# A two-layer hybrid attention trunk on eight cores: squares, norm powers and final scalings moved, and one rotation table computed a slab later

**Profiler page.** One profiled execution on the slowest core, in us unless ns is written; L12 is line 12 of the kernel. 1 busy time (PEld: TensorE's weight loads), 2 busy tenths in 40 slices (PEclk: granted clock), 3 DMA queues, 4 the chain that ended last, 5 costly groups with the idle time before them and its releaser, 6 DMA issues.

```text
span 2002.6 us, 36671 instructions; the slowest of 8 cores (1987.4 to 2002.6 us)
## 1 busy us (share of the span) xinstructions
PE 1896.1 (95%) x14267; PEld 1039.5 (52%) x14532; DVE 1255.6 (63%) x2725; ACT 1225.6 (61%) x2333; POOL 168.8 (8%) x416
## 2 busy tenths in 40 slices
PE   4899999999999999999999999999999999999996
PEld 2355565655556564444445555555555556555453
DVE  3676656457665545576776766654676655377868
ACT  2457485855748577666535466576555757676664
POOL 5000000000000000001020000000000000000000
PEclk9999999999999999999999999999999999999998
DMA  9532212122211194748842211121221209445523
GB/s 180 131 101 77 68 50 67 46 66 79 74 51 49 46 244 131 242 134 193 173 136 67 67 45 59 46 58 33 62 64 56 54 11 228 138 133 170 158 75 121
DMA packets 84790, 199.43 MB, mean 100 GB/s; under 512 B 9750, under 2 KB 26890, under 8 KB 82058
## 3 DMA queue, kind: packets, MB, share of 16 engines
q1 hardware_dynamic: 75050, 167.19, 26.1%
q0 software_dynamic: 9568, 29.89, 9.1%
HBM read 172.27 MB, written 52.03 MB: 112 GB/s over the span
## 4 chain that ended last, share of the span: by engine, by line
PE 78%; DVE 9%; ACT 5%; DMA 3%; issue 3%; POOL 1%; POOLq 0%; DVEq 0%; SPq 0%
PE psa L105 77%; ACT sb_pt L112 3%; PE psa L108 1%; DVE sb_sc L116 1%; DMA sb_w<-w_in 1%; ACT sb_sc L112 1%; DVE sb_hb L124 1%; DVE sb_pt L116 1%; DMA rows<-sb_rwo 1%; DVE sb_mx L124 1%; POOL sb_rwc L116 1%; DVE sb_qb L116 1%; DVE sb_qa L127 1%; DMA sb_ckt<-rows 1%; DMA sb_rb<-rows 1%
## 5 line engine op out<-in xcount | busy, mean ns | idle before, releaser
L112 ACT ACTIVATE sb_pt<-psa 128x512 bf16<-128x512 f32 (+3 forms) x1248 | 608.1, 557 | 85.4 <-PE psa L105 75.9
L105 PE MATMUL psa<-sb_hb,sb_w 128*128 128x512 bf16 x2490 | 602.1, 382 | 22.1 <-DVE sb_sg L124 7.0
L105 PEld LDWEIGHTS psa<-sb_hb,sb_w 128*128 128x128 bf16 x2560 | 243.0, 98 | 294.3 <-issue 12.9
L105 PE MATMUL psa<-sb_qb,sb_ckt 128*128 128x512 bf16 (+3 forms) x1224 | 322.5, 346 | 6.3 <-ACT sb_pt L112 1.5
L116 DVE TENSOR_TENSOR sb_pt<-sb_pt,sb_eb 128x256 bf16<-128x256 bf16 (+2 forms) x608 | 176.4, 295 | 138.5 <-ACT sb_pt L112 127.9
L105 PE MATMUL psa<-sb_w,sb_hb 128*128 128x512 bf16 x1011 | 237.3, 379 | 3.8 <-DVE sb_qa L127 1.1
L105 PE MATMUL psa<-sb_ckvt,sb_pt 128*128 128x129 bf16 x2176 | 224.1, 220 | 8.5 <-POOL sb_pt L133 5.1
L105 PEld LDWEIGHTS psa<-sb_ckvt,sb_pt 128*128 128x128 bf16 x2176 | 168.7, 98 | 99.5 <-POOL sb_pt L133 8.1
L105 PE MATMUL psa<-sb_qa,sb_ka 128*128 128x256 bf16 (+3 forms) x855 | 197.3, 296 | 4.6 <-ACT sb_pt L112 2.5
L105 PEld LDWEIGHTS psa<-sb_va,sb_pt 128*128 128x128 bf16 x2240 | 134.9, 98 | 89.8 <-DVE sb_pt L116 18.8
L112 ACT ACTIVATE sb_sc<-psa 128x512 f32<-128x512 f32 x161 | 96.1, 597 | 131.0 <-PE psa L105 126.0
(11 more groups left out here) (164 smaller groups left out, 2494.5 us busy)
## 6 DMA issues: line engine op xcount, KB each, us to landing
sb_xs<-x SPq DMA_DIRECT2D x72, 256.0 KB, 3.6
mixd<-sb_mx SPq DMA_DIRECT2D x128, 128.0 KB, 1.9
sb_xs<-h SPq DMA_DIRECT2D x56, 256.0 KB, 3.5
sb_w<-w_in POOLq DMA_DIRECT2D x24, 512.0 KB, 16.9
sb_rb<-rows SPq DMA_DIRECT2D x38, 256.0 KB, 3.6
sb_w<-mixd SPq DMA_DIRECT2D x8, 1024.0 KB, 9.0
sb_w<-x SPq DMA_DIRECT2D x16, 512.0 KB, 13.4
h<-sb_w SPq DMA_DIRECT2D x16, 512.0 KB, 6.6
```

Of the source, the lines that this page charges most:

```text
L105: return self.place(lambda h: h.matmul(out, lhsT=lhsT, rhs=rhs, start=start, stop=stop, skip_group_check=skip))
L112: return self.place(lambda h: h.activation(out=out, in_=in_, func=func, scale=scale))
```

**Timings so far.**

| | before |
|---|---|
| median of 3 runs | 2004.05 us (2003.12 to 2006.33) |
| profiled execution | 2004.15 us |
| span of its slowest core (core 2) | 2002.6 us; all cores 1987.4 to 2002.6 us |
| TensorE busy | 1896.1 us, 95% of the span |
| VectorE busy | 1255.6 us, 63% |
| ScalarE busy | 1225.6 us, 61% |
| GpSimd busy | 168.8 us, 8% |
| chain that ended last, by engine | TensorE 78%, VectorE 9%, ScalarE 5%, DMA 3% |

**Computes.**

```python
cos, sin = rope_tables(positions, B_ROPE)          # angles = positions * inv_freq
h = x
for i in range(2):
    z = rmsnorm(h, norm_mix[i]) @ w_in[i]          # 3008 columns
    q_a, k_a, v_a, gate_a, c_q, c_kv, k_rope_raw, gate_b = split_cols(z, IN_SIZES)
    o_a = chunked_relpos_attention(q_a, k_a, v_a, rel_bias[i])      # 8 heads, a band of 576 keys
    o_b = mla_attention(c_q, c_kv, k_rope_raw, ..., cos, sin)       # 4 heads, block-causal
    h = h + concatenate([o_a * silu(gate_a), o_b * silu(gate_b)]) @ w_out[i]
    gate = sigmoid(rmsnorm(h, norm_ple[i]) @ w_pg[i] + b_pg[i])
    h = h + (p[i] @ w_pe[i]) * gate
return rmsnorm(h, norm_final)
```

**Patch.** In layer 1 the power of the next slab's norm ("xpow") is put at step 0 of a slab's projections instead of 46 steps before their end. The second sequence's positions are loaded after the first slab's projections, and its table ("rope", "sin", "ropeout" of 1) is computed between steps 9 and 36 of the second slab's projections, in other buffers. In the wide stage the squares of slab 1 are taken earlier, four of them beside the output products, and the sums follow each gate product directly. In layer 1 the scalings "final" of the slab before the last are put later, six of the eight, and the last slab's row goes to another buffer.

```diff
         else:
-            more = {6: ("xrow", l, 1)} if n == 0 else {end - 46: ("xpow", l, n + 1), end - 43: ("xrow", l, n + 1)}
+            more = {6: ("xrow", l, 1)} if n == 0 else {0: ("xpow", l, n + 1), end - 43: ("xrow", l, n + 1)}
...
             for k in range(12):
                 steps[k + 1][2].append(("rope", 0, k) if k < 11 else ("sin", 0))
-                steps[end - 32 + k][2].append(("rope", 1, k) if k < 11 else ("sin", 1))
...
-            steps[end - 1][2].extend([("bias", 0, 1), ("xload", 0, 2), ("ropeout", 0), ("tables", 0, 1), ("ropeout", 1)])
+            steps[end - 1][2].extend([("bias", 0, 1), ("xload", 0, 2), ("ropeout", 0), ("tables", 0, 1), ("positions",)])
+        if (l, n) == (0, 1):
+            for k in range(12):
+                steps[2 * k + 9][2].append(("rope", 1, k) if k < 11 else ("sin", 1))
+            steps[36][2].append(("ropeout", 1))
...
         if n == 0:
-            put(i, ("hcast", l, 1, c), ("gsq", l, 1, c))
-            put(i + 2, ("gsum", l, 1, c))
+            if c < 4:
+                put(i, ("gsum", l, 1, c), ("hcast", l, 1, c), ("gsq", l, 1, c + 4))
+            else:
+                put(i, ("gsum", l, 1, c), ("hcast", l, 1, c))
...
                 for c2 in range(8):
-                    put(i + 7 + c2, ("final", l, n, c2))
+                    put(i + (10 + 3 * (c2 // 4) if n == NG - 2 and c2 > 1 else 7 + c2), ("final", l, n, c2))
...
             more += [("hcast", l, 0, k) for k in ((2 * c - 4, 2 * c - 3) if 2 <= c < 6 else ())]
+            more += {4: [("gsq", l, 1, 0), ("gsq", l, 1, 1)], 5: [("gsq", l, 1, 2)], 6: [("gsq", l, 1, 3)]}.get(c, [])
...
                 elif kind == "frow":
-                    if s[2] > 0:
+                    if s[2] == NG - 1:
+                        ac.wait_ge(*C.at("dwide", "gate", 1, NG - 2, 7))
+                    elif s[2] > 0:
                         ac.wait_ge(*C.at("dwide", "final", 1, s[2] - 1, 7))
                     ac.wait_ge(*C.at("prow", *s))
-                    ac.act(RB[:, 1, :], PS[BANK[s]], AF.Copy).then_inc(*C.up("arow", *s))
+                    ac.act(RB[:, int(s[2] < NG - 1), :], PS[BANK[s]], AF.Copy).then_inc(*C.up("arow", *s))
...
             def rope_angle(i, k):
-                pos = (MXf[:, 0:1024] if i == 0 else PTB[:, 1024:2048]).bitcast(I32)
-                ang = MXf[:, 1024:3072].bitcast(F32)
-                ki, kf = PTB[:, 0:1024].bitcast(I32), PTB[:, 0:1024].bitcast(F32)
+                pos = (MXf[:, 0:1024] if i == 0 else CKTf[:, 3072:4096]).bitcast(I32)
+                ang = (MXf[:, 1024:3072] if i == 0 else CKTf[:, 3072:5120]).bitcast(F32)
+                turns = PTB[:, 0:1024] if i == 0 else CKT[:, 2, :]
+                ki, kf = turns.bitcast(I32), turns.bitcast(F32)
...
-                    dv.wait_ge(*(C.at("dpar") if i == 0 else C.at("arope", 0)))
+                    dv.wait_ge(*(C.at("dpar") if i == 0 else C.at("dnorm", 0, 1, 3)))
```

More of the change, by code:

```diff
@@ L274, in spend @@
                 self.on_dve(self.dve, 1.2)
-            elif kind in ("krt", "xout"):
+            elif kind in ("krt", "xout", "rope"):
                 self.on_dve(0.0, 0.65)
@@ L1170, in scalar_program @@
                 if kind == "sin":
-                    tab = ONB[:, :] if s[1] == 0 else QB[:, 4096:6144]
+                    tab = ONB[:, :] if s[1] == 0 else CKTf[:, 3072:5120]
+                    ang = MXf[:, 1024:3072] if s[1] == 0 else tab
                     ac.wait_ge(*C.at("drope", s[1], 10))
-                    ac.act(tab.bitcast(F32), MXf[:, 1024:3072].bitcast(F32), AF.Sin).then_inc(*C.up("arope", s[1]))
+                    ac.act(tab.bitcast(F32), ang.bitcast(F32), AF.Sin).then_inc(*C.up("arope", s[1]))
                 elif kind == "bias":
@@ L1240, in scalar_program @@
                     _, l, n, hh = s
-                    if (l, n) == (0, 1):
-                        for k in range(4):
-                            ac.wait_ge(*C.at(f"rope1_{k}", 2))
                     ac.wait_ge(*C.at("plat", *s))
@@ L1326, in rope_neg @@
             def rope_neg(i):
-                neg = (MXf[:, 3072:4096] if i == 0 else KA[:, 2048:3072]).bitcast(F32)
-                tab = (ONB[:, :] if i == 0 else QB[:, 4096:6144]).bitcast(F32)
+                neg = (MXf[:, 3072:4096] if i == 0 else CKT[:, 2, :]).bitcast(F32)
+                tab = (ONB[:, :] if i == 0 else CKTf[:, 3072:5120]).bitcast(F32)
                 dv.wait_ge(*C.at("arope", i))
@@ L1432, in vector_program @@
                             dv.wait_ge(*C.at("gmem", "qa", l))
-                        if (l, n) == (0, 1):
-                            for k in range(4):
-                                dv.wait_ge(*C.at(f"rope1_{k}", 2))
                         dv.wait_ge(*C.at("pz", l, n, tile))
@@ L1467, in vector_program @@
                     _, l, n, h0 = s
+                    if (l, n) == (0, 2):
+                        for k in range(4):
+                            dv.wait_ge(*C.at(f"rope1_{k}", 2))
                     dv.wait_ge(*C.at("dproj", l, n, T_KR))
@@ L1575, in vector_program @@
                     dv.wait_ge(*C.at("awide", "fsq", l, n, c))
-                    dv.stt(hc, hc, gfin[:, c:c + 1], RB[:, 1, :], ALU.mult, ALU.mult).then_inc(*C.up("dwide", *s))
+                    dv.stt(hc, hc, gfin[:, c:c + 1], RB[:, int(n < NG - 1), :], ALU.mult, ALU.mult).then_inc(*C.up("dwide", *s))
         def pool_program(h):
@@ L1808, in sync_program @@
                            bass.AP(pos_d.tensor, pos_d[0, 0:1].offset, [[SL, 4], [0, 32], [1, SL]])).then_inc(*C.landed("pos0", 0))
-                    sp.dma(PTB[:, 1024:2048].bitcast(I32),
-                           bass.AP(pos_d.tensor, pos_d[1, 0:1].offset, [[SL, 4], [0, 32], [1, SL]])).then_inc(*C.landed("pos1", 1))
                 elif kind == "sin" and s[1] == 0:
@@ L1817, in sync_program @@
                         sp.dma(CS[q * 32:(q + 1) * 32, 1, :], neg if q % 2 == 0 else tab[:, 0:512]).then_inc(*C.landed("cs1", 0, 0))
+                elif kind == "positions":
+                    sp.wait_ge(*C.at("plat", "absorb", 0, 1))
+                    sp.dma(CKTf[:, 3072:4096].bitcast(I32),
+                           bass.AP(pos_d.tensor, pos_d[1, 0:1].offset, [[SL, 4], [0, 32], [1, SL]])).then_inc(*C.landed("pos1", 1))
                 elif kind == "ropeout":
                     i = s[1]
-                    tab = (ONB[:, :] if i == 0 else QB[:, 4096:6144]).bitcast(F32)
-                    neg = (MXf[:, 3072:4096] if i == 0 else KA[:, 2048:3072]).bitcast(F32)
+                    tab = (ONB[:, :] if i == 0 else CKTf[:, 3072:5120]).bitcast(F32)
+                    neg = (MXf[:, 3072:4096] if i == 0 else CKT[:, 2, :]).bitcast(F32)
                     sp.wait_ge(*C.at("drope", i, "neg"))
```

**Outcome.** The edit hardly moved the run time (-0.36%).

The changed kernel took 1996.63 us (median of 5 runs) against 2003.12 us for the kernel before in the runs timed beside it. The ratio is 0.9964, 95% interval [0.9951, 0.9977], so it is faster by about 0.36%, or 7.2 us. Ratios are formed from executions in which no die ran at a visibly lower clock than the other.

What follows compares the result with a forecast made beforehand. TensorE, busy for 95% of the span, was taken as the bound, so only its waits and work after its last matmul count. The terms -3.5 + 1.5 - 1.7 - 2.6 - 1.0 - 1.4 = -8.7 us gave 1995.5 us, range 1990 to 2001.

Steps and rivals of the forecast that it cites:

- squares and sums of the wide stage: Start of the wide stage: TensorE's wait for squares goes, about -1.7 us in layer 0 and -2.6 us in layer 1.
- a stop at the next bank: Layer 1's wide stage: TensorE runs on by one gate, then stops at an embedding bank; -2.6 us of a 4.0 us wait.
- The table out of the first slab: First slab's projections: without about 6.4 us of angle work on VectorE, TensorE's 3.48 us wait for a bank goes, -3.5 us.
- The table in the second slab: Second slab's projections: the 6.4 us fall into ScalarE's and VectorE's gaps, but can hold up an exponential, +1.5 us.
- Net of the table: First and second slabs together: -3.5 us won and +1.5 us lost by moving the second sequence's table, -2.0 us.
- The way to the other side: Second slab: rotation chain and sine stall attention over 10 us, first slab stays bound; about 2009 us, chance of slower 0.03.
- Norm powers of layer 1: Layer 1: TensorE waits 3.5 us for masks on GpSimd; a power moved away from them may save about 1 us.
- Tail: After the last slab: two 0.74 us operations leave VectorE's queue ahead of the last statistic, -1.4 us.

**Why the prediction held, and which of its terms did not.**

The time and the direction were right: 1995.5 us was forecast, by a sum of -8.7 us on the 2004.05 us known then, and 1996.63 us was measured, a ratio of 0.9964 or 7.2 us. That the sum came so close is in part luck. Its largest pair of terms, the second rotation table out of the first slab and into the second, was too small on both sides: -3.5 and +1.5 us were forecast, -5.9 and +8.2 us came. The net is +2.3 us by these two profiles and near zero by the run with the table put back, where -2.0 us was forecast; a larger gain in layer 1's wide stage on the late cores made up part of it.

- **The main cause: squares and sums of the wide stage.** Forecast -1.7 us in layer 0 and -2.6 us in layer 1, because the first sum of squares stood on TensorE behind the third gate product while ScalarE made the square only after the first tanh. That stretch became 1.7 and 2.5 us shorter in the mean of the cores, and 4.1 us in layer 1 in the four cores that end last. With this part alone the kernel took 1998.2 us, 0.9968 [0.9957, 0.9979] of before: nearly all of the measured gain, and the two stretches of its late cores, 2.0 and 4.2 us shorter, add up to it. The step was right. The four late cores gained more because TensorE had waited 1.6 to 4.0 us for the square there, and 0.3 to 1.3 us in the other four, and on three of the four it ran at a lower granted clock for some matmuls behind the wait (0.83 on the slowest core over 10 us). Their norm row comes back later (on the slowest core its read is issued 3.2 us after its write, on the fastest 1.5 us), and the square stood behind the row. The 1.4 us that the forecast took off, for a stop at the next bank, show on two cores of the eight, as 1.3 us.
- **The table out of the first slab: forecast -3.5 us**, because VectorE ran there without a gap and TensorE stood 3.48 us for it. The mechanism was right and its size nearly so, but that one wait was no measure of it: it was over 1.1 us on two cores of eight only. Behind the first 44 us the slab became 2.7 to 3.9 us shorter in the mean of the cores. The whole slab fell by 5.9 us. The term left out was DMA: the positions of the second sequence were no longer loaded at the start, beside the first weights. Seven of eight cores waited for those weights before, one in the changed kernel; with the table put back six wait again, up to 9.7 us in all, and with the table back but that load moved to 42 us, none.
- **The table in the second slab: forecast +1.5 us**, for an exponential held up by a sine and its neighbours. This is the step that failed. It cost 8.2 us. The forecast took VectorE's and ScalarE's gaps as room for the operations, and asked neither when their input lands nor who stands behind them in each engine's order, and it put the change of ScalarE's table at nothing. Issuing the positions earlier gave back 3.6 us; a copy in place of the sine, without the two table loads of 1.28 us, gave back 3.1 us; what the other 1.5 us are stays open.
- **Net of the table.** Forecast -2.0 us. With the table put back and all else changed the kernel took 1995.57 us, 0.9961 [0.9948, 0.9974] beside 0.9964: the move is worth nothing that these runs can measure. The way to the other side that was named, an attention stall above 10 us in the second slab, was nearly met in size and was paid for by the first slab.
- **Norm powers of layer 1: forecast -1.0 us**, by a power taken away from the masks on GpSimd that TensorE waits for. That wait fell from 3.5 to 1.5 us, and layer 1's slabs became 1.7 us shorter; with only the squares changed they are as long as before.
- **Tail: forecast -1.4 us.** Measured 1.2 us, by the mechanism named: two scalings moved behind the last statistic. Neither this part nor the norm powers were run alone; their sizes are read from the lengths of these stretches in the traces.

**What to carry to other kernels.**

A wait at the head of a stage is often an order, not a rate: here ScalarE's squares could have been made long before, and moving eight of them in each layer, with their sums, took 0.3% off the kernel without saving one operation. Work moved into an engine's gaps costs what stands behind it in the queue, so before moving it ask when its inputs land, which later instruction of the same engine another engine waits for, and whether ScalarE must change its table for it and back. And cut both traces at common instructions, over all cores, before believing a sum or one core's longest wait: errors of several us on opposite sides nearly hid each other here.

**What the runs showed of the hardware.**

- **A 256 KB load can be late and hold up others.** The positions, one row of 2 KB for each group of 32 partitions, were issued at 91.14 us and in use only at 105.04 us, and in another order at 42.42 and 59.83 us. Other traffic is part of it: the four loads of `sb_xs` of the same 256 KB issued between 85 and 110 us took 11.3 us in the median, against 3.9 us over the whole kernel. From 102 to 105 us, the last 3 us before the positions were in use, the DMA engines' share was 0.13 at 49 to 51 GB/s, by an estimate (0.13 of 16) about two engines. Placed at the start on the sync engine's queue, the same load goes with waits of TensorE for weights that GpSimd's queue had issued, in seven, seven and six of eight cores of three kernels; in the four kernels without it there, in one, none, none and none. The Trainium skill, "DMA: Bandwidth & Descriptors", says in "Issuing engines are not separate DMA queues" that loads issued by sync and GpSimd run on the same 16 engines and interleave; the traces agree, by the weights' waits of up to 9.7 us in all that appear and go with this load. The same page, in "Rules for kernel authors", says that an outermost dimension of fewer than 16 confines a DMA to at most that many engines; this load's is 4. The share of 0.13 does not speak against it, but no run here varied the pattern.
- **A change of ScalarE's table reaches TensorE twice, there and back.** Each load took 1.28 us, at 136.50 us for the sine and at 161.62 us for the exponentials, and with a copy of 1.05 us in place of the sine and no load the second slab's projections were 3.1 us shorter. The Trainium skill, "ScalarE: Activation LUTs", section "What ACT_TABLE_LOAD costs", gives about 1283 ns for the load, and the trace agrees (1.28 us); the drain of about 1380 ns that it adds is not seen, since the sine starts at 137.79 us, 0.01 us after the load's end.
- **A wait can cost more than its length.** Behind TensorE's wait of 3.96 us in layer 1 of the kernel before, the granted clock was 0.83 over 10 us, part of them at 1.2 GHz, and four matmuls took 1.91 us instead of 1.03 us.
- **Four cores end later than the other four** in both profiles (before 1998.7 to 2002.6 us against 1987.4 to 1991.6 us), one of each neighbouring pair of cores; which of a pair it is changes from execution to execution. Part of it is their later norm rows. Why was not tried.
